# Small loads moved between queues, ranked weights held for the first gather, and the expert tiles in another order, in a two-layer decoder trunk with a mixture of experts

## The chip, the core and the metric

The kernel runs on one core of a Trainium2 chip. The time is in microseconds of the device, from start to end of one launch, and lower is better. The core has a matmul engine (TensorE, PE in the profile, with PEld for its weight loads), VectorE (DVE), ScalarE (ACT), GpSimd (POOL), SyncE (SP), and 16 DMA engines that carry what SyncE, ScalarE and GpSimd issue.

## What is computed

A prompt of 512 tokens and 8 samples of 4 tokens go through two layers with the same weights, all in float32 and with a width of 1024. Layer 0 mixes tokens with causal window means, layer 1 with a gated recurrent block (LRU). Behind each mixer stands a mixture of 16 experts of which a token uses two:

```
gscore = top_k(sel.reshape(-1, 4, 4), 2)[0].sum(-1);  best = argmax(gscore)
_, idx = top_k(where(group == best, sel, -inf), 2)
gates  = normalised scores of the two experts
hid = silu(h @ w_gate[e]) * (h @ w_up[e]) * gates
out = sum over e of hid @ w_down[e]
x = x + g2 * out
```

Shift, scale and gate of every sub-layer come from a conditioning vector through w_mod (1024 x 6144 a layer). An expert has three matrices of 2 MB, so each layer reads 96 MB of expert weights.

## The kernel before

**Weights** come in pieces of 128 x 2048 float32 (1 MiB, 1.05 MB), half a matrix of an expert or a slab of w_mod. There are 18 places: 12 in the six ring buffers, 2 over hT, 4 at the end of `work`. Each piece has its place by a plan at build time (`HELD`, `SLOT`): the place whose contents are used last the soonest. SyncE issues all of them in one fixed order, waiting before each until the place is free (`load_mod`, `load_fixed`, `load_moe`).

**Start.** SyncE and ScalarE load 14 small parameter rows; SyncE then loads x and the w_mod pieces (`load_mod`, 48 in all, 40 of them ahead of the first experts). TensorE turns x, VectorE copies it out, ScalarE squares five of eight chunks (line 1109) and VectorE three. `mod(0)` to `mod(5)` (line 601) are the products with w_mod, each of 8 pieces; the first pieces' places come free as they are used. `pool_mix` is the first mixer, with `pooled_ready` and `mixed_added` between VectorE and TensorE (lines 708 and 1531). ScalarE issues the loads of the samples, the states, the pool weights, the router weights and the router bias behind its first activations (lines 1086 to 1092).

**Experts.** Tokens are put into groups of 32 rows, and four groups make a tile of 128. There are 44 groups and 11 tiles a layer. A place number p from 0 to 13 is an expert by rank of its token count (`order`, known only when the router has run); 14 and 15 are the experts 0 and 1, always there, so that their 12 pieces (the fixed ones) can be loaded early. `GROUP_CAPS` gives the groups of each place: 4 for the places 0 to 2, 3 for 3 to 7, 2 for 8 to 12, 1 for 13, 3 for 14 and 15. `PLACE_ORDER` lays them side by side. Before, that is 14, 15, 0, 1, ... 13, so the tiles are [14 14 14 15], [15 15 0 0], [0 0 1 1], ... up to [9 10 10 11] and [11 12 12 13].

Per tile, GpSimd gathers the rows of x from `h_rows` (line 1937), TensorE turns them (line 721), multiplies by gate and up (`widen`, line 752), turns the hidden rows (line 758) and multiplies by down (`down`, line 774); VectorE scales and GpSimd scatters into `y_rows` (line 1946). The steps of TensorE are g of the next tile between u and down of this one: u(t), g(t+1) first half, turn, g(t+1) second half, down(t). A tile with several places uses four products 32 columns wide side by side; with one place, one product 128 wide (`spans`). The last use of each place decides when SyncE may load over it, and SyncE goes on only in its order.

The ranked pieces (p below 14) wait for `order_ready`; those over `work` also for `list_ready`. The four fixed down pieces stand in SyncE's order behind the first two ranked ones.

**Behind the experts** the last scatter must land, then all engines pass `stage_end`, and ScalarE and SyncE load the two rows of each token (`load_second`). In layer 0 eight late w_mod pieces and then the LRU weights follow; in layer 1 x comes back from `x_rows` into ring 3 and the result is normed and stored (`last_rows`).

Of the kernel before, what the change touches and what calls it, by code (L numbers as in the profile page):

```python
# [5 lines left out]
P = 128  # L6
# [14 lines left out]
def hybrid_trunk_kernel(nc, x_prompt, x_sample, c_prompt, c_sample, state_pool_buf, state_conv_buf, state_lru_h,  # L21
# [7 lines left out]
    NB, SS, _ = x_sample.shape  # L29
    NS = NB * SS  # L30
# [5 lines left out]
    PB = state_pool_buf.shape[2]  # L36
    CW = conv_w.shape[1]
    CH = CW - 1
    NE, F = moe_w_gate.shape[1], moe_w_gate.shape[3]
# [12 lines left out]
    FIXED = 2  # L52
    RANKED = NE - FIXED
    GROUP_CAPS = [4] * 3 + [3] * 5 + [2] * 5 + [1] + [3] * FIXED
    PLACE_ORDER = [*range(RANKED, NE), *range(RANKED)]
    GROUP_OF = [p for p in PLACE_ORDER for _ in range(GROUP_CAPS[p])]
    NTILE = len(GROUP_OF) // 4
    TILE_POS = [GROUP_OF[4 * t:4 * t + 4] for t in range(NTILE)]
# [18 lines left out]
    SPB = DC  # L77
# [5 lines left out]
    NSL = NBATCH * SPB  # L83
# [4 lines left out]
    OF_PARITY = [(NTILE + 1 - b) // 2 for b in range(2)]  # L88
# [32 lines left out]
    with ExitStack() as ctx:  # L121
# [304 lines left out]
        def _(sp):  # L426
# [41 lines left out]
            def load_moe(l):  # L468

                expert = {}  # L470
                for u in LOADS:
                    p, part, h = u
                    if p >= RANKED:
                        load_fixed(l, u)
                        continue
                    if not expert:
                        sp.wait_ge(rt[l]["order_ready"], l + 1)
                    x = SLOT[u]
                    n = HELD[x].index(u)
                    if p not in expert:  # L480
                        expert[p] = sp.value_load(order[0:1, p:p + 1], min_val=0, max_val=NE - 1)
                    if n > 0:
                        wait_used(l, HELD[x][n - 1])
                    elif x < MRING + 2:
                        sp.wait_ge(rt[l]["turn"], 2 * NT)
                    else:
                        sp.wait_ge(rt[l]["list_ready"], 2)
                        sp.wait_ge(rt[l]["rows_stored"], 16 * NT)
                        if l == 0:
                            sp.wait_ge(mod_done, AHEAD // SPB)  # L490
                        else:
                            sp.wait_ge(x_rows_stored[1], 16 * (NT - 3))
                    load_piece(l, expert[p], 2 * part + h, piece[x], piece_loaded[x])
# [42 lines left out]
            load_small(sp, SMALL[1::2])  # L536
            sp.wait_ge(small_loaded, 16 * N_SMALL)
            sp.dma_start(xtok, x_prompt[0].rearrange("(j p) d -> p j d", p=P)).then_inc(in_loaded, 16)
            load_mod(range(NSL))

            sp.dma_start(new_pool_sample[0][:, 0:PB - SS, :], state_pool_buf[0][:, SS:PB, :]).then_inc(copied, 16)
            load_mod(range(NSL, AHEAD))
# [519 lines left out]
        def _(act):  # L1062
# [11 lines left out]
                act.dma_start(dst, src).then_inc(stored, 16)  # L1074

            load_small(act, SMALL[0::2])
            act.wait_ge(lam_exp, 1)
            act.activation(small2[:, DC:2 * DC], small2[:, 0:DC], ACT.Exp).then_inc(lam_exp, 1)

# [3 lines left out]

            act.wait_ge(silu_c, 1)
            act.copy(silu_kept[:, :, :], scT[:, :, 0:NQ]).then_inc(silu_c, 1)
            act.dma_start(xtok_s[0:NS, :], x_sample.rearrange("b s d -> (b s) d")).then_inc(in_loaded, 16)
            act.dma_start(st_rows[0:NB * PB, 0, :], state_pool_buf[0].rearrange("b r d -> (b r) d")).then_inc(state_loaded, 16)
            act.dma_start(st_rows[0:NB * CH, 1, :], state_conv_buf[0].rearrange("b r d -> (b r) d")).then_inc(state_loaded, 16)
            act.dma_start(st_rows[0:NB, 2, :], state_lru_h[0]).then_inc(state_loaded, 16)
            act.dma_start(pw, pool_w[0].rearrange("g (k p) n -> p g k n", p=P)).then_inc(static_loaded, 16)  # L1090
            act.dma_start(rw[:, :, :], router_w.rearrange("(k p) e -> p k e", p=P)).then_inc(static_loaded, 16)
            act.dma_start(rb[:, :], router_b.partition_broadcast(P)).then_inc(static_loaded, 16)

            def mod_rows(n):

# [920 lines left out]
```

## Time and profile before

| | |
|---|---|
| median of three runs | 1021.16 us (1020.9 to 1021.59) |
| the profiled execution | 1022.07 us, its span 1020.3 us |
| TensorE busy | 868.2 us, 85% |
| VectorE, ScalarE, GpSimd busy | 327.6, 181.4, 61.8 us |
| moved by DMA | 310.9 MB, 305 GB/s on the mean |
| of it on SyncE's queue | 278.45 MB |

The page divides the span into 40 slices of 25.5 us. Layer 0's experts run from 157.5 to 414.6 us and layer 1's from 724 to 986 us. Between them lie the end of layer 0 and the LRU, in which the DMA carries little (1 to 89 GB/s in most slices). A timeline row gives start, duration, engine (with q for its queue of issues), line, operation, output and inputs, and how many were merged, then in brackets the idle time ahead of it and what ended it.

### The profile page before, as it was taken

Reading aid. Unit: us, or ns where it says so; the run is one execution under the profiler, and the core shown is the slowest. Engines: PE = TensorE matmul, PEld = TensorE weight load, DVE = VectorE, ACT = ScalarE, POOL = GpSimd, SP = SyncE. Lnnn points to the kernel's source line nnn. Section 1 sums busy time; section 2 is a strip of 40 time slices with the busy share of each in tenths; the row PEclk is TensorE's granted clock in tenths of the full one; section 3 lists DMA queues with packets and bytes.
Section 4 is the critical chain, followed back from the end, with each engine's and each line's share of the span. In section 5 each row is a group of like instructions: output and inputs, shape, how many; then the busy total and the mean of one; then the engine's idle time right before and its main releaser. Section 6 shows DMA issues by size and latency. Waiting matters only on the chain. (4 is left out here: it accounts for less than half of the span.)

```text
span 1020.3 us, 16022 instructions
## 1 busy us (share of the span) xinstructions
PE 868.2 (85%) x6734; PEld 433.0 (42%) x6734; DVE 327.6 (32%) x714; ACT 181.4 (18%) x337; POOL 61.8 (6%) x142
## 2 busy tenths in 40 slices
PE   3378869999999998279999999986699999999840
PEld 2233524333333332157888788855233333333210
DVE  6176661211211111172430138248211121121117
ACT  1121501000000000031111670454100000000003
POOL 1000010000011000000000000000100000001000
PEclk9589779999999999679999999978799999999995
DMA  7999699999999999899022001226999999999986
GB/s 264 397 420 368 286 405 419 420 421 397 352 417 412 389 424 420 336 352 329 1 83 83 1 5 78 83 89 251 422 318 314 322 316 405 421 387 417 422 298 243
DMA packets 58697, 310.90 MB, mean 305 GB/s; under 512 B 8157, under 2 KB 11533, under 8 KB 27897
## 3 DMA queue, kind: packets, MB, share of 16 engines
q1 hardware_dynamic: 46272, 278.45, 68.9%
q0 software_dynamic: 6336, 17.83, 4.8%
q10 hardware_dynamic: 6017, 13.58, 3.8%
q8 instruction: 54, 0.88, 0.3%
q14 instruction: 18, 0.15, 0.0%
HBM read 294.16 MB, written 21.28 MB: 309 GB/s over the span
## 5 line engine op out<-in xcount | busy, mean ns | idle before, releaser
L752 PE MATMUL banks<-ring,work 128*32 128x512 f32 x1872 | 271.6, 599 | 7.0 <-DMA ring<-in_moe_w_up_dram 5.3
L752 PE MATMUL banks<-work 128*32 128x512 f32 x624 | 141.5, 593 | 0.0
L752 PEld LDWEIGHTS banks<-ring,work 128*32 128x32 f32 x1872 | 72.4, 110 | 135.4 <-issue 130.0
L774 PE MATMUL banks<-ring,work 128*32 128x512 f32 x1008 | 127.6, 592 | 0.8 <-DMA hT<-in_moe_w_down_dram 0.8
L965 PE MATMUL banks<-hT,ring 128*128 128x272 f32 x512 | 118.6, 393 | 1.1 <-issue 0.8
L965 PEld LDWEIGHTS banks<-hT,ring 128*128 128x128 f32 x512 | 96.9, 190 | 22.8 <-issue 2.0
L1746 DVE SCALAR_TENSOR_TENSOR work<-banks,work 128x512 f32<-128x512 f32 x44 | 33.0, 751 | 189.9 <-PE banks L774 189.0
L752 PE MATMUL banks<-hT,work 128*32 128x512 f32 x320 | 71.9, 594 | 0.0
L774 PEld LDWEIGHTS banks<-ring,work 128*32 128x32 f32 x1008 | 36.2, 110 | 72.7 <-issue 72.7
L1733 DVE TENSOR_TENSOR work<-work,banks 128x512 f32<-128x512 f32 x22 | 15.1, 688 | 147.1 <-PE banks L752 147.1
L774 PE MATMUL banks<-work 128*32 128x512 f32 x240 | 57.1, 593 | 4.4 <-DMA ring<-in_moe_w_down_dram 2.7
L752 PEld LDWEIGHTS banks<-work 128*32 128x32 f32 x624 | 35.8, 110 | 39.3 <-issue 38.3
L1216 ACT COPY work<-banks 128x256 f32<-128x256 f32 x22 | 8.2, 372 | 249.3 <-PE banks L758 249.3
L774 PE MATMUL banks<-hT,work 128*32 128x512 f32 x160 | 49.8, 593 | 1.8 <-DMA work<-in_moe_w_down_dram 1.8
L1946 POOL DMA_INDIRECT y_rows<-work,yrows x22 | 22.3, 1016 | 457.0 <-DVE work L1746 457.0
L601 PE MATMUL banks<-ring,work 128*32 128x512 f32 x384 | 44.7, 617 | 0.0
L1205 ACT COPY work<-banks 128x512 f32<-128x512 f32 x22 | 12.9, 587 | 155.1 <-PE banks L721 155.1
L721 PE MATMUL banks<-ident,work 128*128 128x128 f32 x176 | 26.2, 294 | 6.8 <-DMA work<-h_rows,toks 6.8
L721 PEld LDWEIGHTS banks<-ident,work 128*128 128x128 f32 x176 | 21.9, 195 | 23.7 <-issue 23.4
L1737 DVE COPY work<-banks 128x256 f32<-128x256 f32 x22 | 9.3, 424 | 67.6 <-PE banks L758 67.6
L989 PE MATMUL banks<-work,ring 128*128 128x272 f32 x128 | 29.6, 393 | 1.0 <-issue 1.0
L1020 PE MATMUL banks<-work,ring 128*128 128x272 f32 x128 | 29.9, 393 | 0.1
(286 smaller groups left out, 881.6 us busy)
## 6 DMA issues: line engine op xcount, KB each, us to landing
ring<-in_w_mod_dram SPq DMA_DIRECT2D x48, 1024.0 KB, 16.0
ring<-in_moe_w_up_dram SPq DMA_DIRECT2D x48, 1024.0 KB, 10.9
ring<-in_moe_w_gate_dram SPq DMA_DIRECT2D x42, 1024.0 KB, 9.8
ring<-in_moe_w_down_dram SPq DMA_DIRECT2D x42, 1024.0 KB, 10.9
work<-in_moe_w_gate_dram SPq DMA_DIRECT2D x14, 1024.0 KB, 11.8
work<-in_moe_w_down_dram SPq DMA_DIRECT2D x14, 1024.0 KB, 12.5
work<-in_moe_w_up_dram SPq DMA_DIRECT2D x12, 1024.0 KB, 10.1
hT<-in_moe_w_gate_dram SPq DMA_DIRECT2D x8, 1024.0 KB, 12.6
```

What stands on the lines that cost most here:

```text
L601: last = pe.matmul(bk[j * QW:(j + 1) * QW, :], scT[:, i, :], piece[MOD_SLOT[u]][:, j * HALF:(j + 1) * HALF], start=(i == 0), stop=(i == SP ...
L721: last = pe.transpose(bank[4 + c // 4][:, (c % 4) * P:(c % 4 + 1) * P], xg[b].rearrange("t (p k) -> t k p", k=DC)[:, c, :], ident[:, :])
L752: last = pe.matmul(bank[part][c0:c0 + cn, :], xe[b][:, k, c0:c0 + cn], w[:, kk, :], start=(k == 0), stop=(k == DC - 1))
L774: last = pe.matmul(bank[2 + half][c0:c0 + cn, :], hidT[b][:, k, c0:c0 + cn], w[:, kk, half * HALF:(half + 1) * HALF], start=(k == 0), stop ...
L965: last = pe.matmul(bank[2 * (i % 2) + h][:, 0:H2], w[:, k, :], hT[:, k, h * H2:(h + 1) * H2], start=(k == 0), stop=(k == DC - 1))
L989: last = pe.matmul(bank[4 * (i % 2) + 2 * which + h][:, 0:H2], wai[:, which, g, k, m * P:(m + 1) * P], xcT[:, BC * g + k, h * H2:(h + 1) * ...
L1020: last = pe.matmul(bank[m % 4][:, 0:H2], w_out(k, m), ybT[:, k, H2:T], start=(k == 0), stop=(k == DC - 1))
L1205: act.copy(xe[b][:, 0:4, :], bank[4][:, :].rearrange("p (c t) -> p c t", c=4)).then_inc(q["xe_copied"], 1)
L1733: dve.tensor_tensor(hid[b], sg[b], bank[1][:, :], ALU.mult).then_inc(q["hid_done"], 1)
L1737: dve.tensor_copy(hidT[b][:, 2:4, :], bank[7][:, 0:2 * P].rearrange("p (c t) -> p c t", c=2)).then_inc(q["ht_copied"], 1)
L1746: dve.scalar_tensor_tensor(ys[b][:, part], bank[2 + h][:, :], info[:, 0, 0:1], ys[b][:, part], ALU.mult, ALU.mult).then_inc(q["ys_copied"], 1)
L1946: pool.indirect_dma_start(y_rows[l], bass.IndirectOffsetOnAxis(yrows[b][:, :], 0), ys[b], None, bounds_check=2 * T - 1, oob_is_err=False). ...
```

## The change

Three things. The loads of the samples and states are issued by ScalarE before its first activation, and those of the pool weights, router weights and router bias by SyncE between the eighth and the ninth w_mod piece. `load_moe` waits, before the first ranked piece, also for the landing of the first gather. `PLACE_ORDER` is 14, 15, then the places with three and two groups by turns, 13, and last the places with four, so the tiles are [14 14 14 15], [15 15 3 3], [3 8 8 4], [4 4 9 9], [5 5 5 10], [10 6 6 6], [11 11 7 7], [7 12 12 13], [0 0 0 0], [1 1 1 1], [2 2 2 2].

```diff
-    PLACE_ORDER = [*range(RANKED, NE), *range(RANKED)]
+    PLACE_ORDER = [*range(RANKED, NE), 3, 8, 4, 9, 5, 10, 6, 11, 7, 12, 13, 0, 1, 2]
...
                     if not expert:
                         sp.wait_ge(rt[l]["order_ready"], l + 1)
+                        sp.wait_ge(ts["gathered0"], 16 * (l * OF_PARITY[0] + 1))
...
-            load_mod(range(NSL))
+            load_mod(range(SPB))
+            sp.dma_start(pw, pool_w[0].rearrange("g (k p) n -> p g k n", p=P)).then_inc(static_loaded, 16)
+            sp.dma_start(rw[:, :, :], router_w.rearrange("(k p) e -> p k e", p=P)).then_inc(static_loaded, 16)
+            sp.dma_start(rb[:, :], router_b.partition_broadcast(P)).then_inc(static_loaded, 16)
+            load_mod(range(SPB, NSL))
```

ScalarE at the start of the program, behind its parameter loads, before:

```order
L1078 ACT_TABLE_LOAD
L1078 ACTIVATE small<-small 128x8 [waits lam_exp]
L1081 ACT_TABLE_LOAD
L1081 ACTIVATE work<-work 128x9x8 [waits turned_out]
L1085 COPY silu_kept<-work 128x72 [waits silu_c]
L1086 DMA work<-in_x_sample_dram 32x1024
L1087 DMA work<-in_state_pool_buf_dram 120x1024
L1088 DMA work<-in_state_conv_buf_dram 24x1024
L1089 DMA work<-in_state_lru_h_dram 8x1024
L1090 DMA work<-in_pool_w_dram 128x8x256
L1091 DMA rw_flat<-in_router_w_dram 128x8x16
L1092 DMA rb<-in_router_b_dram 128x16
```

And now:

```order
L1083 DMA work<-in_x_sample_dram 32x1024
L1084 DMA work<-in_state_pool_buf_dram 120x1024
L1085 DMA work<-in_state_conv_buf_dram 24x1024
L1086 DMA work<-in_state_lru_h_dram 8x1024
L1088 ACT_TABLE_LOAD
L1088 ACTIVATE small<-small 128x8 [waits lam_exp]
L1091 ACT_TABLE_LOAD
L1091 ACTIVATE work<-work 128x9x8 [waits turned_out]
L1095 COPY silu_kept<-work 128x72 [waits silu_c]
L1112 ACTIVATE hT<-xT 128x544 [waits turned_out]
```

Three of the loads are gone from ScalarE, and the squares of x (the last row) follow its activations at once.

SyncE ahead of and in layer 0's experts, from the fixed up pieces on, before:

```order
L453 DMA ring<-in_moe_w_up_dram 128x2048 [waits mod_used] x4
L481 TENSOR_LOAD order [waits r_order_ready]
L453 DMA hT<-in_moe_w_gate_dram 128x2048
L453 DMA hT<-in_moe_w_gate_dram 128x2048
L453 DMA ring<-in_moe_w_down_dram 128x2048 [waits mod_used] x4
L453 DMA work<-in_moe_w_up_dram 128x2048 [waits mod_done,r0_rows_stored,r0_list_ready] x2
```

And now:

```order
L454 DMA ring<-in_moe_w_up_dram 128x2048 [waits mod_used] x4
L483 TENSOR_LOAD order [waits t_gathered0,r_order_ready]
L454 DMA hT<-in_moe_w_gate_dram 128x2048
L454 DMA hT<-in_moe_w_gate_dram 128x2048
L454 DMA ring<-in_moe_w_down_dram 128x2048 [waits mod_used] x4
L454 DMA work<-in_moe_w_up_dram 128x2048 [waits mod_done,r0_rows_stored,r0_list_ready] x2
```

Six pieces that did not wait for the list now stand behind the gather, four of them the fixed down pieces.

TensorE in the last tile of layer 0, up, turn and down, before:

```order
L752 MATMUL banks<-ring,work 32x512 x32
L758 MATMUL banks<-ident,work 128x128 x4
L774 MATMUL banks<-hT,work 32x512
L774 MATMUL banks<-ring,work 32x512 x2
L774 MATMUL banks<-work 32x512
```

And now:

```order
L758 MATMUL banks<-ring,work 128x512 x8
L764 MATMUL banks<-ident,work 128x128 x4
L780 MATMUL banks<-ring,work 128x512 x8
```

Four products of 32 columns have become one of 128, in the three last tiles.

## Rows read from the trace of the kernel before

**Rows 1.** The page: GB/s in 40 slices of 25.5 us.

```profile
GB/s 264 397 420 368 286 405 419 420 421 397 352 417 412 389 424 420 336 352 329 1 83 83 1 5 78 83 89 251 422 318 314 322 316 405 421 387 417 422 298 243
```

**Rows 2.** Windows of the start: length, busy us (instructions) of each engine, clock, DMA, GB/s.

```profile
90.00:95.00 5.00, 5.00 (x37) 2.36 (x39) 3.13 (x6) 1.26 (x2) 0.00 (x0) 1.00 0.57 188
115.00:130.00 15.00, 14.28 (x114) 8.72 (x114) 9.70 (x44) 9.15 (x17) 2.09 (x3) 0.70 0.46 165
```

**Rows 3.** Timeline of the start, all engines.

```profile
17.04 22.15 ACTq L1092 DMA_DIRECT2D rb<-in_router_b_dram  x1
...
20.95 2.45 DVE L1364 COPY xT<-banks 128x512 f32<-128x512 f32 x4 [0.16 <-PE banks L586]
...
39.23 2.84 ACT L1109 ACTIVATE hT<-xT 128x544 f32<-128x544 f32 x5 [29.83 <-issue]
```

**Rows 4.** Timeline of TensorE: the turn of tile 1's and tile 2's rows.

```profile
166.50 1.16 PE L721 MATMUL banks<-ident,work 128*128 128x128 f32 x8
...
189.14 1.16 PE L721 MATMUL banks<-ident,work 128*128 128x128 f32 x8
```

**Rows 5.** Timeline of TensorE in layer 0's last tile: the rows with a wait.

```profile
394.95 3.64 PE L752 MATMUL banks<-ring,work 128*32 128x512 f32 x32 [1.33 <-DMA ring<-in_moe_w_up_dram]
399.92 3.64 PE L752 MATMUL banks<-ring,work 128*32 128x512 f32 x32 [1.33 <-DMA ring<-in_moe_w_up_dram]
404.42 0.75 PE L758 MATMUL banks<-ident,work 128*128 128x128 f32 x4 [0.86 <-DVE work L1733]
406.05 0.59 PE L774 MATMUL banks<-hT,work 128*32 128x512 f32 x1 [0.88 <-DMA work<-in_moe_w_down_dram]
411.03 0.63 PE L774 MATMUL banks<-work 128*32 128x512 f32 x3 [1.34 <-DMA ring<-in_moe_w_down_dram]
```

**Rows 6.** DMA queues from 193.93 to 216.57 us: packets, MB, share of 16 engines.

```profile
q1 hardware_dynamic: 1191, 8.68, 92.1%
q0 software_dynamic: 288, 0.80, 8.9%
```

**Rows 7.** Timeline of the first mixer: the second modulation product and the groups.

```profile
66.05 7.07 PE L601 MATMUL banks<-ring,work 128*32 128x512 f32 x64
...
76.40 1.96 PE L708 MATMUL banks<-work 128*128 128x512 f32 x4
...
78.57 1.98 PE L708 MATMUL banks<-work 128*128 128x512 f32 x4
...
79.39 1.41 DVE L1531 SCALAR_TENSOR_TENSOR xT<-banks,gateT,xT 128x512 f32<-128x512 f32 x2
```

**Rows 8.** Timeline of TensorE: the first turn of layer 0's experts.

```profile
157.51 1.13 PE L721 MATMUL banks<-ident,work 128*128 128x128 f32 x8 [0.26 <-DMA work<-h_rows,toks]
```

**Rows 9.** Windows of one tile's length in layer 0.

```profile
316.40:339.10 22.70, 22.70 (x212) 7.57 (x206) 4.03 (x6) 1.56 (x3) 2.45 (x4) 1.00 1.01 392
```

**Rows 10.** Timeline of TensorE: the first products of the LRU.

```profile
460.56 14.90 PE L965 MATMUL banks<-hT,ring 128*128 128x272 f32 x64 [0.29 <-POOLq L395]
```

**Rows 11.** Timeline behind layer 0's experts.

```profile
416.32 0.98 POOL L1946 DMA_INDIRECT y_rows<-work,yrows  x1 [19.84 <-DVE work L1746]
...
424.82 2.95 ACTq L1237 DMA_DIRECT2D work<-y_rows  x5
...
442.60 1.21 DVE L1796 TENSOR_TENSOR work<-work 32x1024 f32<-32x1024 f32 x1
```

**Rows 12.** Timeline behind layer 1's experts.

```profile
982.65 0.42 SPq L566 DMA_DIRECT2D ring<-in_final_g_dram  x1
...
985.60 0.59 PE L774 MATMUL banks<-ring,work 128*32 128x512 f32 x1
...
987.85 0.98 POOL L1946 DMA_INDIRECT y_rows<-work,yrows  x1 [19.85 <-DVE work L1746]
991.96 2.65 SPq L518 DMA_DIRECT2D work<-y_rows  x5
```

**Rows 13.** Timeline ahead of layer 1's experts.

```profile
703.70 2.09 SPq L453 DMA_DIRECT2D ring<-in_moe_w_down_dram  x4
...
714.96 1.07 POOL L1937 DMA_INDIRECT work<-h_rows,toks  x1 [0.91 <-POOL toks L1934]
...
723.95 1.94 PE L721 MATMUL banks<-ident,work 128*128 128x128 f32 x8 [6.55 <-DMA work<-h_rows,toks]
```

More of the change, by code:

```diff
@@ L54, in hybrid_trunk_kernel @@
     GROUP_CAPS = [4] * 3 + [3] * 5 + [2] * 5 + [1] + [3] * FIXED
-    PLACE_ORDER = [*range(RANKED, NE), *range(RANKED)]
+    PLACE_ORDER = [*range(RANKED, NE), 3, 8, 4, 9, 5, 10, 6, 11, 7, 12, 13, 0, 1, 2]
+    assert sorted(PLACE_ORDER) == list(range(NE))
     GROUP_OF = [p for p in PLACE_ORDER for _ in range(GROUP_CAPS[p])]
@@ L1076, in _ @@
             load_small(act, SMALL[0::2])
+            act.dma_start(xtok_s[0:NS, :], x_sample.rearrange("b s d -> (b s) d")).then_inc(in_loaded, 16)
+            act.dma_start(st_rows[0:NB * PB, 0, :], state_pool_buf[0].rearrange("b r d -> (b r) d")).then_inc(state_loaded, 16)
+            act.dma_start(st_rows[0:NB * CH, 1, :], state_conv_buf[0].rearrange("b r d -> (b r) d")).then_inc(state_loaded, 16)
+            act.dma_start(st_rows[0:NB, 2, :], state_lru_h[0]).then_inc(state_loaded, 16)
             act.wait_ge(lam_exp, 1)
@@ L1085, in _ @@
             act.copy(silu_kept[:, :, :], scT[:, :, 0:NQ]).then_inc(silu_c, 1)
[L1086 to L1092, printed above, removed]
             def mod_rows(n):
```

## The prediction

> **What bounds the kernel now.** I read the page's row of DMA rates first, then the windows of the start, then each engine's own timeline there, and last the expert layers tile by tile. TensorE and the 16 DMA engines are both close to full, so each stage asks which of them ends last.
>
> Start (0 to 157.5 us). The DMA engines run near 420 GB/s from 50 us on, except in two windows: a share of 0.57 over 5 us and one of 0.46 over 15 us, together 2.2 + 8.1 = 10.3 us of idle DMA [rows 1, 2]. They starve because a ring piece is freed only by TensorE's modulation products, and those run late. Why late: ScalarE is held for 22.15 us while it issues the small router_b load, so its squares of x start at 39.23, though VectorE had its last copy of x at 23.4 [rows 3].
>
> Expert layers. With every tile's weights there, one tile follows another after 22.64 us (166.50 to 189.14) [rows 4]. In layer 0 only the last tile waits for weights: 1.33 + 1.33 + 0.88 + 1.34 us, 4.9 in all [rows 5]; from 393.6 to 414.6 it takes 21.0 us, so 16.1 without them. So the order before is bound by TensorE almost to its end, and the DMA has room in the middle: 352 GB/s in one slice [rows 1]. When backlogged, a tile's time moves 8.68 MB of weights, and the gather and the scatter take 8.9% of it [rows 6]. That makes 8.28 pieces of 1.05 MB in 20.6 us, **2.49 us a piece**, plus 2.0 us for a gather and scatter. The waiting steps agree: 394.95 to 399.92 for two pieces [rows 5].
>
> **Part 1: the small loads.** ScalarE's seven issues behind its first two activations become four, ahead of its first table load, where it has nothing else to do. SyncE takes three (pool weights, router weights, router bias) after eight modulation pieces. ScalarE can then square at about 23.4 us, 15.8 earlier [rows 3]. Not all of that reaches the end, for now the transfers decide. The second modulation product needs pieces 8 to 15; by then 0.75 + 2.1 + 16.8 + 1.1 = 20.8 MB have to land (parameters and samples, x, 16 pieces, pool weights). Before, 14.5 MB had landed by 45 us [rows 1]; at 0.415 MB/us the rest takes 15 us, and with 2 us to land it is about 62 us. That product ends near 62.5, not 73.1. Behind it are 1.4 us of copy and turn and two group products of 2.2 us (76.40 to 78.57); VectorE can add the second group at 68.4 and be done at 69.1, where it was at 80.8 [rows 7]. The chain from here on moves by about **11.3 us**, and the first expert tile from 157.5 [rows 8] to 146.2.
>
> The DMA gains less. The bytes up to the last fixed gate and up piece are 0.75 + 2.1 + 1.1 + 41.9 + 0.7 + 2.2 + 8.4 + 0.4 = 57.5 MB; before, the slices give 56.5 MB by 157.5 [rows 1], so these landed at about 160. Of the 10.3 idle us some 2 remain (the ring still waits for the fourth product, but h_rows are written then). I take 151, between 149 (none remain) and 155 (SyncE, behind loads with 1,024 small pieces each, leaves the ring empty for some us; the nearest row is ScalarE's own 22.15 [rows 3]).
>
> The Trainium skill ("DMA: Bandwidth & Descriptors", Issuing engines are not separate DMA queues) says that moving a DMA to another issuer saves only the sequencer's time, which is usually small. Here the sequencer's time has a row, 22.15 us [rows 3]; were it small, as usual, part 1 would give nothing and layer 0 would end some 9 us later than I forecast.
>
> **Part 2: the order of the tiles.** Before, tiles 1 to 10 bring in 1, 1, 1, 1, 1, 2, 1, 2, 2, 2 new experts of 6 pieces. Now it is 1, 2, 1, 2, 1, 2, 2 and then 1, 1, 1. So 11 experts are wanted by tile 7 instead of 8. Between the fixed up pieces and the last half of tile 7's down product stand 4 fixed down pieces, 66 ranked ones and 2 gate pieces of expert 0: 72, plus seven gathers and scatters. At 2.51 us (2.49 when backlogged; a mixed tile of before runs at 392 GB/s [rows 9], so a little more) this is 72 x 2.51 + 7 x 2.0 + 2 to land = 196.8 us: 151 + 196.8 = 347.8. Behind that point are half a down product, two tiles and the last one, 3.45 + 2 x 22.7 + 16.1 = 65.0 us of TensorE, with 6 pieces a tile, which the DMA brings easily. TensorE's own time in the layer is 414.6 - 157.5 - 4.9 = 252.2 us, so without waits it would be at that point at 146.2 + 187.2 = 333.4. **The DMA decides**: layer 0 ends at 412.8 instead of 414.6, **-1.8**. The 11.3 us are eaten by 14.4 us of new waits, most in tiles 6 and 7. Ends for a piece: 2.49 (-1.4 us), and 2.63 (+8.6 us), which it is if all of 157.5 to 411.0, less 22 for eleven gathers, is spread over layer 0's 88 pieces [rows 5, 8].
>
> The last three tiles hold one expert each, so their four 32-column products side by side become one of 128. Columns streamed are the same; the nearest row is the 128x128 product in the LRU, 64 of 272 columns in 14.9 us [rows 10], 233 ns each and thus 438 for 512, against 430 for the four together. Six tiles x 48 x 0 to 8 ns = 0 to +2.4 us; I take **+0.5**, near the low end, since the excess looks like a fixed time per instruction. Fewer instructions gain nothing, as the stream already sets the pace.
>
> **Part 3: behind layer 0.** Before, the scatter of the last tile goes out at 416.32 into a full DMA, the stage opens at 424.82, 8.5 us later, and the rows of y are added from 442.60 for the last of them [rows 11]. Now six of eight late modulation slots are free by tile 9 and seven pieces land before the end. In layer 1 the same scatter, with little in flight, takes 987.85 to 991.96, 4.1 us [rows 12]. That is -4.4; the five pairs of y_rows, without three modulation pieces between them, some 3 less. **-7** (-9 to -3). If the late pieces land after the end, this cover is gone.
>
> **Part 4: the hold, layer 1.** Behind SyncE's new wait are two gate pieces and four fixed down ones; before, these go out by 705.8, ahead of the gather at 714.96, which has landed by 723.95, 9.0 us later [rows 13]. Held, the gather meets only the stores of x and h rows. Bounds 4.1 us [rows 12] and 9.0; I take 4.4, nearest the idle scatter: 719.3. The price is six pieces not brought in advance, and it counts because the DMA decides here too: 719.3 + 1.5 to start + 196.8 + 65.0 = 982.6, against 986.2 for the end of the last product [rows 12]: **-3.6**. In layer 0 the hold costs nothing: the gather lands while the up pieces still run.
>
> **Part 5: the end.** The last of x_rows, the gate rows and final_g went out by 983.1, before the last products ended [rows 12], and the 2.1 MB of x_rows before them. Its ring slot 6 is now used last by the very last down half, so 2.9 MB start with the scatter: 7 us of DMA. The scatter lands 2.5 to 4.4 us later: **+3.3**.
>
> Sum: -1.8 + 0.5 - 7 - 3.6 + 3.3 = -8.6. The profiled execution took 1022.07 (span 1020.3); 1013.5 by it. The median is 0.9 below it: **1012.6, say 1013**.
>
> **Rivals.**
> - *The DMA falls further behind* (slower). Each 0.01 us a piece costs 1.44 us over both layers. From 2.57 nothing is left of the gain; at 2.62, +15.8: about 1028. For it: the rate of 392 in a mixed tile [rows 9]. Against: the backlogged slices run at 419 to 424 GB/s [rows 1].
> - *The router loads stall SyncE as they stalled ScalarE.* The ring starves before pieces 8 to 11; the fixed pieces land 6 to 9 us later, and layer 0 with them: 1019 to 1022.
> - *The gather takes 9 us anyway*, since this one's 9.0 us may be its own time and not its wait [rows 13]. Then the hold is a pure loss of 4.6 us: 1017 to 1018.
> - *The balance is better than counted*: TensorE stays the bound in both layers, waits vanish and the early start is kept. -14 in layer 0 and -11 in layer 1: 988, and with part of the waits left 990 to 1000.
>
> **Chances.** Forecast (1008 to 1018.5) 0.50, slower DMA 0.20, SyncE stall 0.10, slow gather 0.10, better balance 0.10. Some 0.2% (2 us) is what a measurement of this kernel can tell. Faster by more: 0.68 (forecast, slow gather, the balance, less what of them ends near 1019), within: 0.11 (the stall), slower: 0.21. The range 1003 to 1026 leaves out most of the better balance and the far end of the slower DMA.
>
> **What would show it.** ScalarE's squares at 23 to 24 us and the stage of tile 0 near 146. TensorE waits of 10 to 15 us in tiles 6 and 7 of each layer and none in tiles 8 to 10. Layer 0's last product near 413; scatter to stage 4 to 5 us. The layer-1 gather landing 4 to 5 us after its issue. It is wrong if tiles 2 to 4 wait already (a piece costs more than 2.55), or if ring pieces 8 to 11 go out late.

## The result, and the profile after

The changed kernel takes 1017.89 us (median of 8, 1016.95 to 1020.71) against 1021.1 for the kernel before (median of 8). The ratio is 0.9971, with a 95% interval of 0.9957 to 0.9985: a gain of 3.0 us, where I had forecast 8. The profiled execution took 1017.33, its span is 1015.6 us.

The span is 4.7 us shorter than that of before. Stage by stage (all times from the timelines):

| | before | after | measured | forecast |
|---|---|---|---|---|
| first turn of layer 0's experts | 157.51 | 147.73 | -9.8 | -11.3 |
| layer 0's last product ends | 414.6 | 412.5 | -2.1 | -1.3 |
| from there to layer 1's first gather | 300.4 | 295.1 | -5.3 | -7 |
| gather to first turn | 9.0 | 4.4 | -4.6 | -4.6 |
| first turn to layer 1's last product | 262.2 | 265.0 | +2.8 | +1.0 |
| from there to the end of the span | 34.1 | 38.7 | +4.6 | +3.3 |

The first row is no term of its own but contained in the second. The sum of the others is -4.6.

The page of after, GB/s in 40 slices of 25.4 us, answers to [rows 1]:

```profile
GB/s 314 395 423 422 342 420 419 420 421 420 420 421 421 421 421 412 221 217 311 1 83 83 1 60 25 88 106 177 373 420 420 422 420 421 422 421 420 227 152 243
```

From the sixth slice to the fifteenth all stand at 419 to 421, where before had 352, 389 and 397 among them: the new order keeps the DMA at its full rate up to 380 us. A full DMA alone does not say that it is the bound, though. It also carries 419 to 424 GB/s from 375 to 400 us, where TensorE waits for nothing; what shows the bound are TensorE's waits for weights below.

The timeline of the start, ScalarE's queue and SyncE's (q), answers to [rows 3]; behind it TensorE's first turn, to [rows 8]:

```profile
10.78 3.18 SPq L542 DMA_DIRECT2D work<-in_pool_w_dram  x1
14.00 18.09 SPq L543 DMA_DIRECT2D rw_flat<-in_router_w_dram  x1
22.62 2.85 ACT L1112 ACTIVATE hT<-xT 128x544 f32<-128x544 f32 x5 [12.75 <-DVE xT L1367]
32.14 3.50 SPq L544 DMA_DIRECT2D rb<-in_router_b_dram  x1
...
147.73 1.13 PE L727 MATMUL banks<-ident,work 128*128 128x128 f32 x8 [0.26 <-PEq L396]
```

ScalarE squares at 22.6 us instead of 39.2. The stall has not gone: SyncE now stands for 18.09 us on the router weights. It costs little there, since eight modulation pieces are queued already: windows of the trace have 422 GB/s from 12 to 25.4 us and 418 from 26 to 32 us, and only behind them 373 (32 to 36 us) and 343 (36 to 42 us).

TensorE in layer 0, the waits for weights in tiles 6 and 7, answers to [rows 5]. The row at 311.89 has no wait and shows the same number of products at their usual length:

```profile
305.95 5.34 PE L758 MATMUL banks<-ring,work 128*32 128x512 f32 x32 [2.22 <-DMA ring<-in_moe_w_gate_dram]
311.89 3.64 PE L758 MATMUL banks<-ring,work 128*32 128x512 f32 x32
316.52 0.62 PE L780 MATMUL banks<-work 128*32 128x512 f32 x2 [0.99 <-DMA work<-in_moe_w_down_dram]
321.49 0.62 PE L780 MATMUL banks<-work 128*32 128x512 f32 x2 [1.32 <-DMA work<-in_moe_w_down_dram]
326.46 3.64 PE L758 MATMUL banks<-ring,work 128*32 128x512 f32 x32 [0.24 <-DMA ring<-in_moe_w_up_dram]
331.43 0.59 PE L758 MATMUL banks<-hT,work 128*32 128x512 f32 x1 [1.33 <-DMA ring<-in_moe_w_up_dram]
343.62 3.64 PE L780 MATMUL banks<-ring,work 128*32 128x512 f32 x32 [0.91 <-DMA ring<-in_moe_w_down_dram]
348.61 0.59 PE L780 MATMUL banks<-hT,work 128*32 128x512 f32 x1 [1.34 <-DMA ring<-in_moe_w_down_dram]
```

The steps of 4.97 us between neighbours (316.52, 321.49, 326.46, 331.43) are two pieces of 2.49 us each, the pace that [rows 5] had. Two shorter ones stand ahead of these rows (1.69 us at 268.24 and 0.94 at 285.03), so that all are 11.0 us; none follows in tiles 8 to 10. The products behind the longest wait (305.95) took 5.34 us instead of 3.64, and the granted clock was 0.58 from 306 to 308 us and 0.73 from 308 to 311.3, where it had been 1.00 up to the wait.

The turns of the rows of tiles 9 and 10 answer to [rows 4]. All products between the two are now 128 columns wide:

```profile
352.18 1.16 PE L727 MATMUL banks<-ident,work 128*128 128x128 f32 x8
...
374.25 1.05 PE L727 MATMUL banks<-ident,work 128*128 128x128 f32 x8
```

That is 22.07 us from tile to tile instead of 22.64.

Behind layer 0's experts, answering to [rows 11]:

```profile
414.11 0.98 POOL L1949 DMA_INDIRECT y_rows<-work,yrows  x1 [14.90 <-DVE work L1749]
417.43 2.60 SPq L520 DMA_DIRECT2D work<-y_rows  x5
...
434.84 1.21 DVE L1799 TENSOR_TENSOR work<-work 32x1024 f32<-32x1024 f32 x1
```

The stage opens 3.3 us behind the scatter instead of 8.5. The last rows of y are added 17.4 us later; before it was 17.8.

Ahead of layer 1's experts, answering to [rows 13], and windows of the same time (columns as in [rows 2]):

```profile
707.54 1.07 POOL L1940 DMA_INDIRECT work<-h_rows,toks  x1 [0.91 <-POOL toks L1937]
...
711.89 1.95 PE L727 MATMUL banks<-ident,work 128*128 128x128 f32 x8 [1.65 <-DMA work<-h_rows,toks]
712.60 0.92 SPq L454 DMA_DIRECT2D hT<-in_moe_w_gate_dram  x2
713.57 2.75 SPq L454 DMA_DIRECT2D ring<-in_moe_w_down_dram  x4
```

```profile
704.00:708.00 4.00, 4.00 (x22) 3.73 (x21) 2.93 (x16) 0.00 (x0) 0.79 (x2) 0.50 0.02 4
708.00:712.00 4.00, 1.27 (x12) 0.81 (x12) 1.37 (x6) 0.00 (x0) 1.90 (x3) 0.50 0.47 122
```

TensorE's first turn, which waits for the gather, starts 4.4 us after its issue, as forecast. The DMA had little to do meanwhile (shares 0.02 and 0.47), with six pieces ready to go.

Behind layer 1's experts, answering to [rows 12]:

```profile
977.06 0.39 SPq L566 DMA_DIRECT2D ring<-x_rows  x1
...
978.53 0.98 POOL L1949 DMA_INDIRECT y_rows<-work,yrows  x1 [14.90 <-DVE work L1749]
987.19 2.54 SPq L520 DMA_DIRECT2D work<-y_rows  x5
```

x_rows starts 1.5 us ahead of the last scatter. From the scatter's issue to the loads behind it are now 8.7 us instead of 4.1.

### The profile page after: what moved, and what is told of

Same layout as the page of the kernel before. It is cut to its first block and busy times, and to the rows that moved or that the text cites. A ratio compares the mean times of both kernels' runs of the same rounds, so it can differ in the third digit from the quotient of the medians.

```text
span 1015.6 us, 14264 instructions
## 1 busy us (share of the span) xinstructions
PE 870.4 (86%) x5870; PEld 448.6 (44%) x5870; DVE 327.6 (32%) x714; ACT 181.4 (18%) x337; POOL 61.8 (6%) x142
## 5 line engine op out<-in xcount | busy, mean ns | idle before, releaser
L758 PE MATMUL banks<-ring,work 128*32 128x512 f32 (+1 forms) x1568 | 259.0, 605 | 8.4 <-DMA ring<-in_moe_w_gate_dram 6.2
L780 PE MATMUL banks<-ring,work 128*32 128x512 f32 (+1 forms) x832 | 134.9, 593 | 4.2 <-DMA ring<-in_moe_w_down_dram 3.2
L758 PE MATMUL banks<-work 128*32 128x512 f32 (+1 forms) x432 | 135.3, 594 | 1.1 <-DMA work<-in_moe_w_gate_dram 0.9
L758 PEld LDWEIGHTS banks<-ring,work 128*32 128x32 f32 (+1 forms) x1568 | 77.0, 117 | 117.2 <-issue 112.9
L971 PEld LDWEIGHTS banks<-hT,ring 128*128 128x128 f32 x512 | 96.9, 190 | 22.8 <-issue 2.0
L780 PEld LDWEIGHTS banks<-ring,work 128*32 128x32 f32 (+1 forms) x832 | 42.5, 116 | 76.2 <-issue 74.8
L758 PE MATMUL banks<-hT,work 128*32 128x512 f32 (+1 forms) x240 | 65.0, 594 | 2.7 <-DMA ring<-in_moe_w_up_dram 2.7
L758 PEld LDWEIGHTS banks<-work 128*32 128x32 f32 (+1 forms) x432 | 38.2, 122 | 54.4 <-issue 53.6
L607 PE MATMUL banks<-ring,work 128*32 128x512 f32 x384 | 48.0, 642 | 4.9 <-DMA ring<-in_w_mod_dram 4.9
L780 PE MATMUL banks<-work 128*32 128x512 f32 (+1 forms) x160 | 43.0, 593 | 4.9 <-DMA work<-in_moe_w_down_dram 4.9
L780 PE MATMUL banks<-hT,work 128*32 128x512 f32 x128 | 35.7, 593 | 2.7 <-DMA ring<-in_moe_w_down_dram 2.7
L995 PE MATMUL banks<-work,ring 128*128 128x272 f32 x128 | 29.6, 393 | 1.0 <-issue 1.0
L727 PEld LDWEIGHTS banks<-ident,work 128*128 128x128 f32 x176 | 22.0, 195 | 18.2 <-issue 17.8
L1026 PE MATMUL banks<-work,ring 128*128 128x272 f32 x128 | 29.9, 393 | 0.1
L1018 PE MATMUL banks<-work,ring 128*128 128x272 f32 x128 | 29.6, 393 | 0.4 <-issue 0.4
```

Source lines behind the costliest of these rows:

```text
L607: last = pe.matmul(bk[j * QW:(j + 1) * QW, :], scT[:, i, :], piece[MOD_SLOT[u]][:, j * HALF:(j + 1) * HALF], start=(i == 0), stop=(i == SP ...
L727: last = pe.transpose(bank[4 + c // 4][:, (c % 4) * P:(c % 4 + 1) * P], xg[b].rearrange("t (p k) -> t k p", k=DC)[:, c, :], ident[:, :])
L758: last = pe.matmul(bank[part][c0:c0 + cn, :], xe[b][:, k, c0:c0 + cn], w[:, kk, :], start=(k == 0), stop=(k == DC - 1))
L780: last = pe.matmul(bank[2 + half][c0:c0 + cn, :], hidT[b][:, k, c0:c0 + cn], w[:, kk, half * HALF:(half + 1) * HALF], start=(k == 0), stop ...
L971: last = pe.matmul(bank[2 * (i % 2) + h][:, 0:H2], w[:, k, :], hT[:, k, h * H2:(h + 1) * H2], start=(k == 0), stop=(k == DC - 1))
L995: last = pe.matmul(bank[4 * (i % 2) + 2 * which + h][:, 0:H2], wai[:, which, g, k, m * P:(m + 1) * P], xcT[:, BC * g + k, h * H2:(h + 1) * ...
```

## The experiments

Each run was timed in five rounds beside the kernel before on the same chip. Single executions of one kernel lie up to 7 us apart (e5_loads_hold: 999.95 to 1007.12), so the ratios carry the verdicts and the timelines say where.

### One part of the change at a time

**e1_loads**: the kernel before with the small loads moved (the last hunk of the diff and ScalarE's four loads ahead of its activations), old order, no hold.

> The kernel before with the small loads moved and nothing else. The start of the expert tiles should move from 157.5 to about 147.7 us, as in the changed kernel. Theory A (the early start is worth its 10 us as long as the weights keep up, and in the old order they do until the last tiles): the last tile's waits grow from 4.9 us to 5 to 8 us, layer 0's last product ends 7 to 10 us earlier, nothing changes behind it, and the time is 1012 to 1014 us. Theory B (in the old order the places for pieces are full in the middle of the layer, so that an earlier start of the transfers gives nothing there): layer 0's end moves by only 2 to 4 us and the time is 1017 to 1019 us.

Measured: 1008.94 us, ratio 0.9885 (0.9868 to 0.9902). Theory A holds for layer 0; the time is 3 us below its range. Timeline of TensorE in layer 0's last two tiles:

```profile
380.37 0.59 PE L778 MATMUL banks<-work 128*32 128x512 f32 x1 [1.25 <-DMA work<-in_moe_w_down_dram]
385.34 3.64 PE L756 MATMUL banks<-ring,work 128*32 128x512 f32 x32 [1.33 <-DMA ring<-in_moe_w_up_dram]
390.32 3.64 PE L756 MATMUL banks<-ring,work 128*32 128x512 f32 x32 [1.33 <-DMA ring<-in_moe_w_up_dram]
...
400.84 0.63 PE L778 MATMUL banks<-work 128*32 128x512 f32 x3 [1.12 <-DMA ring<-in_moe_w_down_dram]
```

5.0 us of waits, like before. The first turn comes at 147.08, 10.4 us earlier, and the last product ends at 404.5, 10.1 us earlier. In the old order the whole early start reaches the end of the layer. Theory A had nothing change behind it, but layer 1 from first turn to last product is 259.7 us instead of 262.2, with 4.1 us of waits instead of 7.0. Why that is stays open; these are single profiled executions.

**e2_order**: the kernel before with the changed `PLACE_ORDER` alone.

> The kernel before with the new order of the expert tiles and nothing else. Both theories: waits for weights of 10 to 16 us in tiles 3 to 7 of layer 0, layer 0's end about 8 us later, the scatter behind it 5 us shorter, the last scatter 4.5 us longer. Theory A (the order as such costs, each layer ends later by the waits): 1025 to 1029 us. Theory B (the order pays, since in layer 1, where the six pieces go out ahead of the gather, it has few waits): 1018 to 1022 us.

Measured: 1024.94 us, ratio 1.0051 (1.0033 to 1.0068). Theory A, at the edge of its range: the order alone makes the kernel slower. In layer 0 it has ten waits for weights from 276 to 357 us, 13.1 us in all, in the same tiles as the changed kernel.

**e3_hold**: the kernel before with the one added wait.

```diff
                         sp.wait_ge(rt[l]["order_ready"], l + 1)
+                        sp.wait_ge(ts["gathered0"], 16 * (l * OF_PARITY[0] + 1))
```

> The kernel before with the wait for the first gather and nothing else. The gather of layer 1 lands 4.4 us behind its issue instead of 9.0, and the six pieces go out 10 us later. Theory A (the transfers decide when the layer ends, so what counts is the 10 us): last product of layer 1 about 4 to 6 us later, 1024 to 1027 us. Theory B (the places are full in the middle and the pieces catch up): the 4.6 us of the gather stay as a gain, 1016 to 1018 us.

Measured: 1016.28 us, ratio 0.9964 (0.9950 to 0.9977). Theory B. TensorE's first turn comes 4.2 us after the gather's issue (713.12 to 717.34), and from there to the last product it is 260.3 us, no longer than the 262.2 of before. The six pieces go out at 718.05, some 17 us later against the gather than in the kernel before, and in the old order they catch up: the waits for weights are 4.4 us, against 7.0 before.

**e4_nohold**: the changed kernel without that wait.

> The changed kernel without the wait for the first gather, that is, loads and order alone. The gather of layer 1 takes 9 us again. Theory A (the transfers decide): the waits for weights in layer 1 shrink from 14 us by up to 10, the last product ends about 4 to 5 us earlier than in the changed kernel, 1012 to 1014 us. Theory B (the hold is what my forecast took it for, a gain of its own): 1020 to 1023 us.

Measured: 1014.52 us, ratio 0.9939 (0.9923 to 0.9955), below that of the change (0.9957 to 0.9985); the two intervals just miss each other. It is theory A, 0.5 us above its range. Timeline of layer 1, first turn and all waits for weights that TensorE has there:

```profile
715.24 1.95 PE L726 MATMUL banks<-ident,work 128*128 128x128 f32 x8 [6.07 <-DMA work<-h_rows,toks]
...
890.95 0.59 PE L757 MATMUL banks<-hT,work 128*32 128x512 f32 x1 [1.04 <-DMA ring<-in_moe_w_up_dram]
902.86 3.64 PE L779 MATMUL banks<-ring,work 128*32 128x512 f32 x32 [0.73 <-DMA ring<-in_moe_w_down_dram]
907.83 0.59 PE L779 MATMUL banks<-hT,work 128*32 128x512 f32 x1 [1.33 <-DMA ring<-in_moe_w_down_dram]
```

The changed kernel has more and longer ones. Of it:

```profile
870.40 3.64 PE L758 MATMUL banks<-ring,work 128*32 128x512 f32 x32 [2.40 <-DMA ring<-in_moe_w_gate_dram]
876.31 3.64 PE L758 MATMUL banks<-ring,work 128*32 128x512 f32 x32 [1.60 <-DMA ring<-in_moe_w_gate_dram]
881.27 0.62 PE L780 MATMUL banks<-work 128*32 128x512 f32 x2 [1.32 <-DMA work<-in_moe_w_down_dram]
886.22 0.62 PE L780 MATMUL banks<-work 128*32 128x512 f32 x2 [1.30 <-DMA work<-in_moe_w_down_dram]
```

From first turn to last product it is 256.5 us without the hold and 265.0 with it: 8.5 us lost for the 4.2 won at the gather. Of the 8.5, 7.0 are such waits (10.1 us against 3.1). The first of the six pieces goes out 12.5 us ahead of the gather without the hold (694.26 to 706.73) and 5.1 us behind it with the hold (707.54 to 712.60).

**e5_loads_hold**: the changed kernel with the old order.

> The changed kernel with the old order of the tiles: loads and hold. In the old order the hold alone gave a ratio of 0.9964 (its six pieces caught up in the middle, where places are full) and the loads alone 0.9885. Theory A (hold and loads touch different layers, so they add; the order is what costs): 0.985, about 1005 us. Theory B (the hold pays only from noise or overlaps with the loads): 1008 to 1010 us.

Measured: 1004.97 us, ratio 0.9842 (0.9816 to 0.9868). Theory A. Leaving one of the three parts out gives five times the gain of all three (16.1 us against 3.0).

Side by side, as ratios to the kernel before:

| | old order | changed order |
|---|---|---|
| neither | 1 | 1.0051 |
| hold | 0.9964 | not run |
| loads | 0.9885 | 0.9939 |
| loads and hold | 0.9842 | 0.9971 |

The order costs 5.2 us by itself, 5.5 with the loads and 13.2 with loads and hold. The hold gains 3.7 to 4.4 us in the old order and loses 3.3 in the changed one. In the old order with the loads, it lengthens layer 1 from first turn to last product by only 0.9 us (259.7 to 260.6).

The profiles of e1_loads and e4_nohold say where the order costs. From first turn to last product it takes 264.9 us instead of 257.4 in layer 0, but 256.5 instead of 259.7 in layer 1. From the last scatter to the loads behind it are 3.3 us instead of 8.0 in layer 0, and 8.7 instead of 5.0 in layer 1. So layer 0 is where the order loses.

### The last scatter

**e7_x_place**: the changed kernel with x_rows read back into ring 2 instead of ring 3.

```diff
-        x_last = [ring[3][:, j * D:(j + 1) * D] for j in range(NPT)] + [ring[4][:, 0:D]]
+        x_last = [ring[2][:, j * D:(j + 1) * D] for j in range(NPT)] + [ring[4][:, 0:D]]
...
-            for x in (6, 7):
+            for x in (4, 5):
```

> The changed kernel with the last load of x_rows put into ring 2 (places 4 and 5, last used in tiles 9 and 8) instead of ring 3 (place 6, last used by the very last down half). Theory A (the last scatter is 4.6 us longer since 2.1 MB of x_rows start with it): scatter to the second loads back to about 4.5 us, time 3.5 to 4.6 us less than the changed kernel: 1013 to 1014 us. Theory B (the scatter is slow for another reason, such as 128 rows of one expert landing together): no change, 1017 to 1018 us.

Measured: 1012.12 us, ratio 0.9921 (0.9903 to 0.9939), by the ratios 5.1 us below the change. Theory A, 0.9 us below its range. The x rows, the gate rows and final_g, which SyncE issues one behind the other, are all out by 951.5 us. Timeline of its end:

```profile
978.63 0.98 POOL L1949 DMA_INDIRECT y_rows<-work,yrows  x1 [14.90 <-DVE work L1749]
981.93 2.55 SPq L520 DMA_DIRECT2D work<-y_rows  x5
```

3.3 us instead of 8.7 with the scatter at the same place (978.5 and 978.6).

### Which load held ScalarE

**e9_rb_only**: the kernel before with the router bias alone moved to SyncE.

```diff
-            load_mod(range(NSL))
+            load_mod(range(SPB))
+            sp.dma_start(rb[:, :], router_b.partition_broadcast(P)).then_inc(static_loaded, 16)
+            load_mod(range(SPB, NSL))
...
-            act.dma_start(rb[:, :], router_b.partition_broadcast(P)).then_inc(static_loaded, 16)
```

> The kernel before with one instruction moved: the router bias goes from ScalarE to SyncE, behind the eighth modulation piece. Pool and router weights stay on ScalarE. Theory A (ScalarE's 22.15 us on this load are a wait for room in its queue behind the two loads of 1,024 small pieces each, so that the last one in the row pays, and without it ScalarE is free at 17.0 us, ahead of the last copy of x): squares at 23 to 24 us, first expert tile at 147 to 149 us, time 1009 to 1012 us, nearly all that the moved loads gave together (0.9885). Theory B (the stall goes over to the load of the router weights, now the last, or SyncE stands still in its place and starves the ring): first expert tile at 152 us or later, 1014 us or more.

Measured: 1009.82 us, ratio 0.9896 (0.9875 to 0.9918), the same as all seven loads moved (0.9868 to 0.9902). Timeline of its start:

```profile
9.73 2.45 SPq L540 DMA_DIRECT2D rb<-in_router_b_dram  x1
11.34 5.67 ACTq L1093 DMA_DIRECT2D rw_flat<-in_router_w_dram  x1
23.09 2.85 ACT L1110 ACTIVATE hT<-xT 128x544 f32<-128x544 f32 x5 [13.56 <-DVE xT L1365]
```

The same instruction took 22.15 us behind the two others on ScalarE [rows 3] and takes 2.45 on SyncE ahead of them. TensorE's first turn of the experts comes at 148.07, within theory A. So the 22.15 us came with its place behind the other loads, not with the load itself; what exactly it waited for there no run shows. The Trainium skill ("DMA: Bandwidth & Descriptors", Issuing engines are not separate DMA queues) says that another issuer saves only the sequencer's time, usually small beside the transfer. Here it was not small: one issue was 22.15 us, and its place was worth 10.6 us of the whole, since ScalarE's squares stood behind it.

### Can both gains be had?

**e6_fixed_first**: loads and changed order, no hold, the fixed pieces ahead of the wait for the router.

```diff
-                for u in LOADS:
+                for u in [u for u in LOADS if u[0] >= RANKED] + [u for u in LOADS if u[0] < RANKED]:
```

> The changed kernel without the hold, and with the four fixed down pieces moved ahead of the wait for the router's order; nothing else moved. In layer 1 they can go out some 10 us or more ahead of the first gather, and only the two ranked gate pieces stand in front of it. Theory A (what makes the gather slow is the 6.3 MB in front of it, and what makes layer 1 long in the new order is the transfers' late start): the gather lands 4 to 5 us behind its issue and the waits in layer 1 stay at 4 to 6 us, so both gains at once: about 1009 to 1011 us. Theory B (the places of the four pieces come free no earlier than the router's order): as without the hold, 1014 to 1015 us.

Measured: 1008.75 us, ratio 0.9889 (0.9871 to 0.9908), against 0.9939 of e4_nohold. Theory A, so far as the gather goes: TensorE's first turn of layer 1 comes 4.4 us behind the gather's issue with no wait held:

```profile
708.20 1.07 POOL L1939 DMA_INDIRECT work<-h_rows,toks  x1 [0.91 <-POOL toks L1936]
...
712.55 1.94 PE L726 MATMUL banks<-ident,work 128*128 128x128 f32 x8 [1.65 <-DMA work<-h_rows,toks]
```

In the one profiled execution, 3.4 us above its kernel's median, 2.1 us of the gain stand between gather and last product (262.9 against 265.0); where the rest lies stays open. In layer 0 it has one wait that e4_nohold has not, 1.94 us at 167.38.

**e12_mixed_alone**: the moved loads and a third order, nothing else.

```diff
-    PLACE_ORDER = [*range(RANKED, NE), 3, 8, 4, 9, 5, 10, 6, 11, 7, 12, 13, 0, 1, 2]
+    PLACE_ORDER = [*range(RANKED, NE), 3, 4, 1, 7, 11, 8, 9, 6, 2, 13, 5, 0, 12, 10]
```

> The moved loads and the third order alone: no hold, and the fixed down pieces where they were. Beside e1_loads (old order, 0.9885) and e4_nohold (changed order, 0.9939) it shows what the order as such is worth. Theory A (a steady order leaves TensorE without waits for weights, so it gains the 5 us of each layer's last tile and the narrow products joined in three tiles): 996 to 999 us, 0.977 to 0.979. Theory B (most of what the third order showed came from the fixed pieces ahead of the router's order): 1002 us or more.

Measured: 996.56 us, ratio 0.9774 (0.9760 to 0.9788). Theory A. The three orders with the same loads and no hold are at 0.9885 (old), 0.9939 (changed) and 0.9774 (third).

What differs is when new experts are wanted, and with it the plan of the places, which no run tells apart from it. The ranked experts wanted by the end of tiles 1 to 10 are 1, 2, 3, 4, 5, 7, 8, 10, 12, 14 in the old order, 1, 3, 4, 6, 7, 9, 11, 12, 13, 14 in the changed one and 1, 2, 3, 5, 7, 8, 9, 11, 12, 14 in the third. Of the page of e12_mixed_alone:

```profile
GB/s 309 397 423 422 412 421 419 419 421 421 421 420 421 421 420 420 314 222 290 1 85 84 1 37 49 85 92 272 421 309 367 421 403 399 421 421 421 418 144 237
```

The DMA is as full in layer 0 as in the changed order, but there it ran after what TensorE waited for, and here TensorE has its weights in time: all its waits for them in the two layers are one of 0.20 us at 391.0.

**e8_mixed_fixed_first**: the third order and the fixed pieces first, in both layers.

> Loads, no hold, the fixed down pieces ahead of the router's order, and a third order of the tiles: 14, 15, 3, 4, 1, 7, 11, 8, 9, 6, 2, 13, 5, 0, 12, 10, in which three four-group experts fill a tile each (tiles 3, 7 and 9) and the rest alternates, so that new experts come in at a steady 1 to 2 a tile. Theory A (the old order leaves the transfers idle in the middle, the new one lets them fall behind in tiles 4 to 7; a steady order does neither): waits for weights in layer 0 below 4 us, in layer 1 below 2, layer 0's last product at 400 to 402, the time 1000 to 1004 us. Theory B (what limits is the number of places, whatever the order): no better than the old order with loads and hold, 1005 to 1008 us.

Measured: 994.88 us, ratio 0.9753 (0.9736 to 0.9771). Theory A, with the waits and layer 0's end (401.2) as it said, but a time 5 us below its range; its interval overlaps that of e12_mixed_alone. TensorE has one wait for weights left in the two layers of experts:

```profile
166.33 0.62 PE L757 MATMUL banks<-ring,work 128*32 128x512 f32 x2 [1.99 <-DMA hT<-in_moe_w_gate_dram]
```

e12_mixed_alone has no such wait, e6_fixed_first had it too: in layer 0 four down pieces now stand ahead of the gate pieces of the first ranked expert.

**e10_mixed_layer1**: the same, with the fixed pieces first in layer 1 only.

> The kernel with the third order (14, 15, 3, 4, 1, 7, 11, 8, 9, 6, 2, 13, 5, 0, 12, 10) and no hold, with the fixed down pieces ahead of the router's order in layer 1 only. In layer 0 they had put four pieces ahead of the two gate pieces of the first ranked expert and cost a wait of 1.99 us at 166.33. Theory A: that wait goes, the rest stays: 0.973, about 993 us. Theory B (the wait only moves to another piece of layer 0): 995 us as with the fixed pieces first in both layers.

Measured: 992.02 us, ratio 0.9727 (0.9703 to 0.9750). The timeline has no wait for weights in either layer, which bears out theory A; the intervals of the two ratios overlap.

**e11_late_pieces**: the same again, and the split of the late modulation pieces moved.

```diff
-    LATE_SPLIT = AHEAD + sum(... <= LAST_USE[HELD[LATE_SLOTS[-1]][-1]] - 2 for x in LATE_SLOTS)
+    LATE_SPLIT = AHEAD + sum(... <= LAST_USE[HELD[LATE_SLOTS[-1]][-1]] - 5 for x in LATE_SLOTS)
```

> The same, and three more of the late modulation pieces go out behind the loads of the two rows instead of ahead of the end of layer 0's experts. With the third order the transfers are still at their full rate when the last scatter goes out, and it takes 8.3 us until the stage opens, where with an empty queue it took 3.3. Theory A (the pieces in front of the scatter are the cause): scatter to stage 3.3 to 5 us, and since the modulation product that needs them comes 30 us later, 988 to 990 us. Theory B (the pieces then stand in front of the LRU weights or the rows of y, and the time is only moved): 992 to 994 us.

Measured: 987.72 us, ratio 0.9684 (0.9661 to 0.9706), the fastest of all: 32.2 us below the kernel before. Theory A. Its interval overlaps that of e10_mixed_layer1 at the edge, but all five executions lie below all five of that kernel. The end of layer 0 in e10_mixed_layer1:

```profile
397.98 0.98 POOL L1948 DMA_INDIRECT y_rows<-work,yrows  x1 [15.03 <-DVE work L1748]
406.32 2.59 SPq L519 DMA_DIRECT2D work<-y_rows  x5
```

and in e11_late_pieces:

```profile
399.41 0.98 POOL L1948 DMA_INDIRECT y_rows<-work,yrows  x1 [15.03 <-DVE work L1748]
403.64 2.69 SPq L519 DMA_DIRECT2D work<-y_rows  x5
406.38 1.95 SPq L437 DMA_DIRECT2D ring<-in_w_mod_dram  x4
```

8.3 us have become 4.2, and the four pieces that now go out at 406.38 delay nothing that is waited for.

## Why the prediction was right and wrong

The direction was right, the size was not: 3.0 us instead of 8. By its steps:

- **What bounds the kernel.** Right. A piece costs 2.49 us when the DMA is full, and the waiting steps of after show the same 4.97 us for two.
- **The start.** ScalarE's squares came at 22.6 (forecast 23.4), the first turn at 147.73 (146.2): -9.8 instead of -11.3. The bound of 155 for the fixed pieces, from SyncE standing still, did not decide, though SyncE did stand for 18 us. The missing 1.5 us arose in the first mixer. The second modulation product, now waiting for its pieces, ended at 61.95 (62.5), but the granted clock was 0.52 from 57 to 62 us and 0.50 from 62 to 66, where before had 1.00 at that point (73 to 77). The first group product took 3.62 us instead of some 1.9, and the second group was added by 70.7, not 69.1. (The two ends that the prediction names, 80.8 and 69.1, are also 11.7 apart and not 11.3.)
- **The order in layer 0.** The layer ended at 412.5 (412.8), with most of the waits in tiles 6 and 7 and the last of them over at 348.6 (347.8). Of the 14.4 us of waits 11.0 stand as waits in the timeline. The layer's length makes them 14.0: 264.7 us, against 252.2 less 0.45 for a wait at 389.98 in the kernel before, which the prediction passed over, and less the 1.1 of the next point. Of the other 3.0 us, 1.7 are the products at 305.95 at the lower clock; 1.3 stay open. "The DMA decides" was right. What the sum did not ask is what the early start would have been worth in the old order: 10.1 us (e1_loads), of which the change keeps 2.1.
- **Full-width products.** Wrong in sign: +0.5 was forecast for six tiles, and the period from tile 9 to tile 10 is 0.57 us shorter in both layers (22.07), the next about as much: some -1.1 a layer. The gain shows only where such tiles follow one another: in the third order, which spreads them out, the periods stay at 22.5 to 22.8. Why is open.
- **Behind layer 0.** -7 was forecast and -5.3 came. The scatter's part was right (-5.2 measured, -4.4 forecast); the "some 3 less" for the rows of y was wrong. The rows take 17.4 us instead of 17.8, so this term was put 2.6 us too large. With three modulation pieces queued behind them (before) or one (after) the pairs are added at the same distances, so those pieces don't stand in their way.
- **The hold in layer 1.** This is the step whose mechanism failed, and by a little the largest miss of the sum (1.8 us). I took the gather's 4.6 us as a gain and priced the six held pieces at "1.5 to start", so that layer 1 as a whole gave -3.6. It gave -1.8 in the two profiled executions: the last wait for weights is over 201.1 us behind the first turn, not 198.3, and the rest takes 63.9 us, not 65.0. And the runs show that the hold itself loses 3.3 us in this order (e4_nohold against the change): the pieces start later, and where the transfers are the bound TensorE waits longer for them, 8.5 us more from first turn to last product for 4.2 won at the gather. My own rule for the layer, that the DMA decides, said so; I didn't apply it to the kernel without the wait.
- **The end.** +3.3 was forecast and +4.6 came, 5.1 by e7_x_place. The mechanism was right, the size was not: I set the added time of the scatter at 2.5 to 4.4 us; it is 4.6 behind 2.9 MB of x rows, gate rows and final_g.

Against the profiled executions the terms miss by 0.8 us to the good in layer 0 and by 1.7, 1.8 and 1.3 to the bad: from -8.6 to -4.6. The last 1.5 us are the two profiled executions themselves, one 1.0 above its kernel's median and the other 0.6 below. So the miss is no single step: the stage behind layer 0, the hold and the end have nearly equal parts in it. Layer 0 came out within 0.8 us, and this is in part luck: the transfers ended 0.8 us late and the tiles behind them were 1.1 us shorter than forecast.

**The rivals.** "The DMA falls further behind" did not come: a piece is 2.49 us. "The router loads stall SyncE" came in part, 18.09 us of stall with no visible price. "The gather takes 9 us anyway" was wrong: it takes 4.1 to 4.4 with the six pieces held (after, e3_hold, e7_x_place) or with only two of them issued, 12 us ahead (e6_fixed_first), and 8.5 to 9.0 with all six ahead of it. "The balance is better than counted" did not come with this order and came with the third one, where both layers run with no waits for weights or next to none.

## What to carry to other kernels

Where two resources are both nearly full, an order of work that needs its inputs early and an order that needs them late can both lose. Of the three orders tried here the best was the one whose demand for new weights grows most evenly; so write down the cumulative demand of each order before choosing one. Before a transfer is held back so that a small urgent one gets through, look for transfers whose place is free even earlier and that can go first. A hold can cost more than it wins where the transfers are the bound (8.5 us for 4.2 here) and next to nothing where they have room to catch up (0.9 us for 4.5 in the old order). And price each part of a combined change also without the others: one of three parts took back four fifths of what the other two gave (13.2 of 16.1 us).

## What was not expected

- One issue on ScalarE, worth 2.45 us elsewhere, took 22.15 us as the third of three loads with small pieces, and moving that one instruction alone gave 10.6 of the 11.7 us that all seven gave.
- Products of 128 columns run a tile in 22.07 us where four side by side with 32 columns each run it in 22.64, but only where such tiles follow each other.
- Behind a wait of 2.22 us of TensorE in layer 0 the granted clock was 0.58 and then 0.73, and 32 products took 1.7 us more than usual. Behind a wait of 2.40 us in layer 1 (870.40) it stayed at 1.00, and 32 products took their usual 3.64 us. What makes the difference no run shows.
- From the last scatter's issue to the loads behind it are 3.3 to 3.4 us with an empty DMA, 3.9 to 5.0 with little in it, and 8.0 to 9.1 with the DMA at full rate when it goes out (the old order and e10_mixed_layer1 in layer 0) or 2.9 MB started just ahead of it (the changed order in layer 1).
